# Four small rearrangements in a fused hybrid decoder layer: conditioning sums, one weight load, key scores, a table load

**Profiler page.** One profiled execution on the slowest core, in us unless ns is written; L12 is line 12 of the kernel. 1 busy time (PEld: TensorE's weight loads), 2 busy tenths in 40 slices (PEclk: granted clock), 3 DMA queues, 4 the chain that ended last, 5 costly groups with the idle time before them and its releaser, 6 DMA issues.

```text
span 1844.0 us, 39370 instructions
## 1 busy us (share of the span) xinstructions
PE 1736.2 (94%) x16252; PEld 1537.9 (83%) x16252; DVE 1088.0 (59%) x1711; ACT 364.4 (20%) x767; POOL 345.2 (19%) x491
## 2 busy tenths in 40 slices
PE   4799999999999799997994999999999999999998
PEld 2599998667567466766994999999999999999997
DVE  1333566445345355447778776677666676667775
ACT  0333544433123134442003000000000000000001
POOL 0000010233333124523116210011000110011511
PEclk8799999988789799999997999999999999999998
DMA  9777743856755725554451654655545554545531
GB/s 361 265 286 289 274 166 132 325 179 203 262 164 200 251 79 154 162 175 143 159 161 46 182 167 154 176 153 174 167 153 155 166 180 145 179 148 173 168 107 52
DMA packets 259243, 333.70 MB, mean 181 GB/s; under 512 B 29922, under 2 KB 198402, under 8 KB 258378
## 3 DMA queue, kind: packets, MB, share of 16 engines
q1 hardware_dynamic: 255026, 324.28, 53.9%
q0 software_dynamic: 3072, 3.15, 0.6%
q10 hardware_dynamic: 978, 3.82, 0.6%
HBM read 323.65 MB, written 7.57 MB: 180 GB/s over the span
## 4 chain that ended last, share of the span: by engine, by line
PE 84%; DVE 6%; DMA 5%; ACT 3%; issue 2%; SPq 0%; POOL 0%; POOLq 0%; DVEq 0%; ACTq 0%
PE bank L1293 16%; PE bank L1295 16%; PE bank L1294 16%; DMA slab<-in_w_ada_dram 4%; PE bank L1367 3%; PE bank L1311 3%; PE bank L1312 3%; PE bank L1313 3%; PE bank L1776 2%; PE bank L1261 1%; PE bank L1562 1%; PE bank L1690 1%; PE bank L1794 1%; PE bank L1694 1%; PE bank L1549 1%
## 5 line engine op out<-in xcount | busy, mean ns | idle before, releaser
L1293 PE MATMUL bank<-arena_hi 128*128 128x288 f32 x2256 | 670.0, 297 | 8.8 <-DVE hT_lo L1976 5.5
L1295 PE MATMUL bank<-arena_hi,slab_lo 128*128 128x288 f32 x2256 | 665.3, 295 | 0.0
L1293 PEld LDWEIGHTS bank<-arena_hi 128*128 128x128 f32 x2256 | 424.5, 188 | 9.8 <-DVE hT_lo L1976 5.8
L1295 PEld LDWEIGHTS bank<-arena_hi,slab_lo 128*128 128x128 f32 x2256 | 426.5, 189 | 0.0
L1294 PE MATMUL bank<-hT_lo,arena_hi 128*128 128x288 f32 x1232 | 365.2, 296 | 0.0
L2446 DVE TENSOR_TENSOR slab_lo<-slab,arena_hi 128x2048 fp32r<-128x2048 f32 x144 | 351.4, 2441 | 4.9
L2445 DVE CAST arena_hi<-slab 128x2048 fp32r<-128x2048 f32 x144 | 178.0, 1236 | 262.9 <-PE bank L1295 262.9
L1294 PE MATMUL bank<-arena_hi 128*128 128x288 f32 x1024 | 302.1, 295 | 0.0
L1294 PEld LDWEIGHTS bank<-hT_lo,arena_hi 128*128 128x128 f32 x1232 | 233.1, 189 | 0.1
L1294 PEld LDWEIGHTS bank<-arena_hi 128*128 128x128 f32 x1024 | 192.2, 188 | 0.0
L825 POOL TENSOR_TENSOR arena<-arena 128x288 f32<-128x288 f32 x64 | 67.2, 1051 | 640.1 <-ACT arena L1196 639.3
(11 more groups left out here) (396 smaller groups left out, 2117.5 us busy)
## 6 DMA issues: line engine op xcount, KB each, us to landing
slab<-in_w_ada_dram SPq DMA_DIRECT2D x48, 2048.0 KB, 9.2
slab<-in_w_up_dram SPq DMA_DIRECT2D x32, 2048.0 KB, 10.6
slab<-in_w_down_dram SPq DMA_DIRECT2D x32, 2048.0 KB, 8.3
slab<-in_w_in_dram SPq DMA_DIRECT2D x14, 2048.0 KB, 8.9
slab<-in_cache_latent_dram SPq DMA_DIRECT2D x128, 128.0 KB, 2.3
slab<-in_w_out_dram SPq DMA_DIRECT2D x8, 2048.0 KB, 9.1
slab<-in_w_in_dram SPq DMA_DIRECT2D x2, 1792.0 KB, 8.2
xT<-in_cache_krope_dram POOLq DMA_DIRECT2D x96, 32.0 KB, 2.3
```

Source lines behind the costliest of these rows:

```text
L1293: pe.matmul(b[0:w, 0:NTOK], w_hi[:, k, 0:w], x_hi[:, k, :], start=(k == 0), stop=False)
L1295: mm = pe.matmul(b[0:w, 0:NTOK], w_lo[:, k, 0:w], x_hi[:, k, :], start=False, stop=(k == KT - 1))
```

**Starting point.**

- time, median of 3 runs: 1829.5 us (1827.53 to 1836.16)
- time of the profiled execution: 1845.72 us
- its span: 1844.0 us
- granted TensorE clock, mean: 0.95
- PE busy / DVE / ACT / POOL: 94% / 59% / 20% / 19%
- chain that ended last: PE 84%, DVE 6%, DMA 5%, ACT 3%
- 366 to 436 us: clock, DMA share: 0.87, 0.71
- 436 to 505 us: 0.80, 0.58
- 567 to 636 us: 0.88, 0.61
- 636 to 705 us: 0.87, 0.39
- 705 to 850 us: 0.99, 0.58

**Computes.**

```python
def _layer(x, c, pos, S0, prev, attend, p):
    mod = jax.nn.silu(c) @ p['w_ada'] + p['b_ada']          # 2048 x 12288
    sh1, sc1, g1, sh2, sc2, g2 = jnp.split(mod[:, None, :], 6, axis=-1)
    h = x * (1.0 + sc1) + sh1
    proj = h @ p['w_in']
    o_r, S, last = _rwkv_group(proj[..., :N_SHIFT], prev, S0, p)
    q_lat, q_rope, lat, kr = _mla_project(proj[..., N_SHIFT:], pos, p)
    ctx = attend(q_lat, q_rope, lat, kr)
    ...

def _latent_attend(q_lat, q_rope, lat, kr, q_pos, k_pos):
    s = (jnp.einsum('qhr,kr->hqk', q_lat, lat)               # rank 256
         + jnp.einsum('qhd,kd->hqk', q_rope, kr)) * scale    # rank 64
    ...

    q_lat = jnp.einsum('bthn,rhn->bthr', q[..., :MLA_NOPE], p['w_uk'])
```

**Modification.** Late conditioning products: before, the four column groups of the array held partial sums over different k, each 512 columns wide, and a product with a selection matrix added the four; now each column group holds the whole sum of its own 128 columns, so the copy is 128 columns wide and one transpose turns it. The load of w_uk is issued before the last pair's state stores, not behind them. In the key scores the rope products of rows 0 to 63 and 64 to 127 alternate, ahead of all latent products, and one wait moves up with them. A one-element square root is put on ScalarE in the last pair.

```diff
@@ -598,12 +598,12 @@
             for n, (h0, nh) in enumerate(((0, 5), (5, 3))):
                 sp.wait_ge(ada_mm, N_ADA + N_LATE - 1 + n)
                 sp.dma_start(quv[n][:, :, 0:nh * QH], qup[:, :, h0 * QH:(h0 + nh) * QH]).then_inc(slab_in[(QUP + n) % RING], 16)
-            states_out(PAIRS - 1)
             s = WUK % RING
             wait_free(WUK)
             sp.wait_ge(e_t, 12 * PAIRS)
             sp.dma_start(ring[s][:, 0:2 * MH * NOPE].rearrange("p (k c) -> p k c", k=2),
                          a["mla_w_uk"][0].rearrange("(k p) h n -> p k (h n)", p=P)).then_inc(slab_in[s], 16)
+            states_out(PAIRS - 1)
             sp.wait_ge(state_out, 16 * 9 * PAIRS)
             sp.dma_start(w_uv, a["mla_w_uv"][0].rearrange("(k p) h n -> p k (h n)", p=P)).then_inc(uv_in, 16)
 
@@ -976,7 +976,7 @@
             def late_copy(g, b):
                 act.wait_ge(ada_mm, N_ADA + 2 * g + 2)
                 act.wait_ge(ada_sum, N_EARLY + g - 1)
-                act.activation(part[:, g % 2, :], b[:, :], ACT.Copy).then_inc(ada_part, 1)
+                act.activation(part[:, g % 2, 0:P], b[:, 0:P], ACT.Copy).then_inc(ada_part, 1)
             late_copy(0, bank[7])
             for c in (1, 3, 5):
                 act.wait_ge(last_turned, c + 1)
@@ -1048,6 +1048,8 @@
                         elementwise(2 * i + 3)
                     if c == 3:
                         late_copy(group + 2, bank[6])
+                if i + 1 == PAIRS:
+                    act.activation(gnv[0:1, 0, 0:1], eps[0:1, 0:1], ACT.Sqrt)
                 if i:
                     act.wait_ge(state_out, i * (16 * 9))
                 pe_done(PE_SNT0)
@@ -1269,11 +1271,6 @@
                     tr = pe.transpose(bank[4 + u][:, m * P:(m + 1) * P], part[:, u % 2, m * P:(m + 1) * P], ident)
                 tr.then_inc(ada_sum, 1)
 
-            def group_turn(b, c0, v):
-                for m in range(4):
-                    mm = pe.matmul(b[:, c0 + 9 * m:c0 + 9 * m + 9], part[:, v, m * P:(m + 1) * P],
-                                   const[:, C_SEL:C_SEL + 9], start=True, stop=True)
-                mm.then_inc(ada_sum, 1)
             for q in range(4):
                 early_product(q)
             turn_parameters()
@@ -1357,15 +1354,16 @@
             kk_widen(0)
 
             def late_piece(L, x, b):
-                s, c, ks = LATE_SLOTS[L % 2], slice(256 * (x % 2), 256 * (x % 2) + 256), range(4 * (x // 2), 4 * (x // 2) + 4)
+                s = LATE_SLOTS[L % 2]
                 if x == 0:
                     pe.wait_ge(slab_in[s], late_ready(L))
                     if L % 2 == 0:
                         pe.wait_ge(mod_ready, N_EARLY + L // 2)
-                for k in ks:
-                    g, kk = 32 * (k % 4), (L % 2) * (KT // 2) + k
-                    mm = pe.matmul(b[g:g + 32, c], cT[:, 9 * kk:9 * kk + 32], half_slab[s][:, k, c],
-                                   start=(kk < 4 and x % 2 == 0), stop=(kk >= KT - 4 and x % 2 == 1))
+                for k in (2 * x, 2 * x + 1):
+                    kk = (L % 2) * (KT // 2) + k
+                    for g in range(4):
+                        mm = pe.matmul(b[32 * g:32 * g + 32, 0:P], cT[:, 9 * kk:9 * kk + 32], half_slab[s][:, k, g * P:(g + 1) * P],
+                                       start=(kk == 0), stop=(kk == KT - 1))
                 if x == 3:
                     mm.then_inc(ada_mm, 1)
 
@@ -1375,7 +1373,7 @@
 
             def late_turn(g, b):
                 pe.wait_ge(ada_part, N_EARLY + g + 1)
-                group_turn(b, 0, g % 2)
+                pe.transpose(b[:, 0:P], part[:, g % 2, 0:P], ident).then_inc(ada_sum, 1)
             late_slab(0, bank[7])
             kk_widen(1)
             late_slab(1, bank[7])
@@ -1782,16 +1780,16 @@
                 pe.wait_ge(sa_kr, m + 1)
                 if m:
                     pe.wait_ge(sa_copied, m)
+                if m >= 3 and m % 2:
+                    pe.wait_ge(sa_ctx_n, (m - 1) // 2)
+                for q in range(4):
+                    for e in range(2):
+                        pe.matmul(bank[5 + e][32 * q:32 * q + 32, 0:P], qrs[64 * e:64 * e + 64, seq[q]],
+                                  krS[64 * e:64 * e + 64, m % 2, q * P:(q + 1) * P], start=True, stop=False)
                 for e in range(2):
-                    b = bank[5 + e]
-                    if e and m >= 3 and m % 2:
-                        pe.wait_ge(sa_ctx_n, (m - 1) // 2)
-                    for q in range(4):
-                        pe.matmul(b[32 * q:32 * q + 32, 0:P], qrs[64 * e:64 * e + 64, seq[q]],
-                                  krS[64 * e:64 * e + 64, m % 2, q * P:(q + 1) * P], start=True, stop=False)
                     for r in range(2):
                         for q in range(4):
-                            mm = pe.matmul(b[32 * q:32 * q + 32, 0:P], qs[:, r, seq[q]], latS[:, m % 2, q, r * 256 + e * P:r * 256 + e * P + P],
+                            mm = pe.matmul(bank[5 + e][32 * q:32 * q + 32, 0:P], qs[:, r, seq[q]], latS[:, m % 2, q, r * 256 + e * P:r * 256 + e * P + P],
                                            start=False, stop=(r == 1))
                 if m % 8 == 7:
                     for part_ in range(3):
@@ -2110,7 +2108,7 @@
             def late_add(g, b):
                 G = N_G0 + g
                 dve.wait_ge(ada_sum, N_EARLY + g + 1)
-                dve.tensor_tensor(mod[:, 4 * G:4 * G + 4, :], b[:, 0:36].rearrange("p (k n) -> p k n", k=4),
+                dve.tensor_tensor(mod[:, 4 * G:4 * G + 4, :], b[:, 0:P].rearrange("p (k n) -> p k n", k=4)[:, :, 0:9],
                                   par[:, 4 * G:4 * G + 4].rearrange("p (k o) -> p k o", o=1).to_broadcast([P, 4, 9]), ALU.add).then_inc(mod_ready, 1)
             cos, sin = const[0:64, C_COS:C_COS + NTOK], const[0:64, C_SIN:C_SIN + NTOK]
```

**Estimate beforehand.** The prediction took TensorE to bound the kernel where the change acts (chain 84% PE, short DMA waits between). Its terms, 9 + 4.5 + 5.5 + 0.5, gave about 19 us, hence 1811 us, range 1798 to 1824.

**After the run.** The kernel now needs 0.57% less time.

The changed kernel takes 1821.88 us (median of 13 runs, 1816.11 to 1838.43) against 1831.68 us before (13 runs, 1825.49 to 1846.42): a ratio of 0.9943, 95% interval 0.992 to 0.9967. That is 10 us faster, where 19 were forecast.

The account below looks back on a forecast made before the run.

Parts of the forecast that it names:

- faster by over 0.5%: Whole kernel: the outcome class given chance 0.77, against 0.18 for within 0.5% and 0.05 for slower.
- late sums: Late conditioning products: turns save some 12 us of TensorE, copies about 1 us; part lost to w_ada waits, 9 us counted.
- key weights: TensorE's 4.7 us wait for w_uk: issued ahead of nine stores, the load lands in time or nearly, saving 4.5 us.
- key scores: Key scores: two rope segments become one, likewise latent; if row halves overlap, 16 blocks save about 0.35 us each, 5.5 us.
- early square root: Square root issued early on ScalarE in the last pair: worth 1 us at most.
- Nothing for the narrow products: Late products: twice as many matmuls of half the width stream as many columns as before, so no cost is counted.
- the rival of 27 ns a record: Late products: 1,024 added records cost 27 ns each, 28 us in all, then about 1838 us; chance of slower 0.05.

**Why the prediction was right in direction and twice too large.**

The forecast was 1811 us, 1798 to 1824; the measured 1821.88 us lies inside, near the slow end, with a gain of 9.8 us where about 19 were summed. The class that was called likeliest, faster by over 0.5%, came only just: 0.57%, with an interval of 0.33 to 0.8%.

**The main cause of the gain** is the part of the change beside the late sums: the kernel with that part alone (key weights ahead of the state stores, key scores alternating, early square root) took 1816.62 us against 1834.32 us before, a ratio of 0.9896 (0.9861 to 0.9931), and the one with the late sums alone 1834.01 us, 0.9985 (0.9959 to 1.0012). By the traces of the kernel before and the changed one, the way from the recurrence's end to the samples' attention fell from 75.6 to 69.9 us and that attention from 134.2 to 130.1 us: 5.7 + 4.1 = 9.8 us. That this equals the measured difference, 1831.68 - 1821.88 = 9.8 us, is in part luck: the two profiled executions lie 27 us apart as a whole, and 2.2 of the 5.7 us are less busy time of TensorE (65.2 to 63.1 us) in a stretch where the granted clock was 0.86 before and 0.93 after. How the parts split the gain is read from the traces alone; they were not run one by one.

**The clock has a share that the prediction did not reckon with.** In 19 runs of the kernel before, the eight with a mean granted clock of 0.957 or less took 1839.7 us in the median, the nine with 0.960 or more 1831.8 us; fitted over all 19, 0.01 of clock goes with 12 us. The median clock was 0.958 there and 0.966 with the late sums put back in the changed kernel. As an estimate from these numbers, some 10 of that kernel's 17.7 us go with the clock, and 7 or 8 are left for the waits and the key scores. Whether the change raises the clock, and how, no run settles.

**Key weights: forecast 4.5 us, measured 3.6 us of wait.** TensorE's wait for w_uk fell from 4.7 to 1.1 us. From the start of the recurrence's last ScalarE copy to the first turned piece of w_uk it took 644.5 - 632.9 = 11.6 us before and 622.0 - 616.1 = 5.9 us after. What is left is the load itself. In the chain of waits of the changed kernel (start us, us, what) it still starts at the end of the recurrence's last copy:

```profile
616.18 0.27 ACT arena L1063
616.45 0.02 issue
616.46 5.53 DMA slab<-in_mla_w_uk_dram
```

The nine stores no longer stand between, but the slot that w_uk is loaded to still belongs to the recurrence until that copy. The prediction had the load land "in time or nearly"; in the changed kernel it was nearly.

**Key scores: forecast 5.5 us, measured 4.1 us in the stretch.** The row halves do overlap: 16 rope records of both halves take 0.38 us where 8 of one half took 0.35 us. A block saves 1.84 - 1.39 = 0.45 us, 16 blocks 7.2 us, and TensorE's busy time in the stretch fell by 130.5 - 124.2 = 6.3 us. Some 2 us came back as idle time: 5.9 us after (130.1 - 124.2), 3.7 us before (134.2 - 130.5), 1.0 us of it a wait for key pages that was not there before. All six kernels that were run with the load of w_uk moved ahead and the key scores alternating show such a wait, 0.7 to 5.8 us, and the two without show none: a part of what these two changes saved ends at the next load.

**Late sums: forecast 9 us, measured nothing that the times resolve.** This is the step that failed. The prediction took TensorE's busy time in the turns, 12 us, and 1 us for the copies, and let go of only some 4 us, for longer waits for slabs of w_ada. The busy time left nearly as forecast, 16.6 to 5.4 us: an eighth of the records stayed, not a quarter, but longer ones (336 for 257 ns). Its place was taken by waiting, and in the recurrence TensorE's idle time is 26.4 us with the new sums and 14.3 us with the old ones, the rest of the code equal (clock 0.97 and 0.95). The new idle time has three heads:

- Slabs of w_ada, 8.2 for 5.0 us (with the groups ahead of the recurrence 10.5 for 8.1). Two slots hold the slabs and a load takes 9 us, so a TensorE that finishes sooner between two loads stands longer at the next.
- Issue, 9.5 for 0.6 us. These are gaps of up to 3.2 us in the midst of a run of matmuls. The next fence is the timeline of TensorE in the changed kernel around one of them (start us, us, engine, what; in brackets the idle time before):

```profile
519.81 0.62 PE L1365 MATMUL bank<-slab,arena 128*32 128x128 f32 x11
523.64 0.41 PE L1365 MATMUL bank<-slab,arena 128*32 128x128 f32 x5 [3.21 <-issue]
```

The DMA queues in that stretch, 519 to 523 us (queue: packets, MB, share of the 16 engines):

```profile
q1 hardware_dynamic: 767, 1.57, 102.4%
q8 instruction: 1, 0.02, 1.5%
```

A block of instructions of 0.02 MB arrives on its own queue while a slab of w_ada keeps all 16 DMA engines full, and TensorE stops eleven records into a piece of 16. Three other gaps (397.4, 459.8 and 585.0 us) have such a block in the stretch around them too. Over the recurrence there are 41 blocks, before 36, one for some 250 weight loads and matmuls of TensorE (10,441 and 9,073 records). The Trainium skill, "Runtime: NRT & Kernel Launch", section "Instruction fetch mechanics", says that the sequencer fetches its instructions in blocks of 16 KiB over its own DMA queue while it executes, and that the cost of crossing a block is mostly hidden. The trace agrees on the blocks' size (0.59 MB in 36 of them), but the cost was not hidden here.

That these gaps are late blocks is more than a coincidence in time. Count TensorE's instructions in the trace from its start, weight loads and its sequencer's own included: the four gaps stand after instructions 7617, 10177, 12737 and 15553, which lie 10, 10 and 11 times 256 apart, and two smaller ones (at 380.5 and 451.7 us) within one instruction of the same grid of 256. The six together are 8.8 of the 9.5 us, and each ended 1.3 to 1.5 us after the packet of a block had. Blocks start later where slab loads fill the DMA engines: a block's packet started 1.1 us (median of 13) after TensorE had crossed the last line of that grid where the DMA engines had been under 20% busy in the 1.5 us ahead, and 2.9 us after it (median of 21) where they had been over 90% busy; ahead of the four gaps it was 3.1 to 4.7 us. Issue idle went from 9.5 to 5.6 us when the late slabs were loaded by half, and to 4.4 us when the late products went back to half as many matmuls; neither alone ended it.

- The recurrence's own chain. TensorE arrived sooner at products that need a copy by ScalarE, and waited 4.1 us for them, not 2.6.

**Nothing for the narrow products: right by the record, wrong by the instruction.** A piece of 16 narrow records takes 0.57 us, as one of 8 wide ones does, and two pieces in a row take as long in the changed kernel (first line) as in the kernel before (second line; start us, us, what):

```profile
490.19 1.01 PE bank L1365 x32
```

```profile
624.77 1.00 PE bank L1367 x16
```

So the rival of 27 ns a record, 28 us in all, did not come about. What the prediction left out is that twice the matmuls also use up the instruction blocks sooner.

**What stays open.** With the slab waits away, and even with the added instructions away as well, the shorter turn brought no difference that the times resolve (0.9838 for both, intervals of about 0.003 to either side), although its idle time rose by only 4.2 of the 8.4 us removed. It is also not settled whether the late sums cost something: with them 0.9943, without them 0.9896, and the intervals overlap a little; multiplied, the ratios of the two parts alone would give 0.988, so the parts do not simply add. The granted clock hides such differences: with the same code in the recurrence (but for the early square root) one profile showed 0.87 there and another 0.95. The early square root was not run alone; before, a table load of 1.28 us stood on ScalarE ahead of the first square root of the GroupNorm, but ScalarE then waited 2.29 us more for VectorE, so the trace shows nothing gained by having the load earlier.

**What to carry to other kernels.**

Busy time that leaves the busiest engine counts only where the next wait on that engine does not end at a fixed time; ahead of a two-slot ring of 9 us loads, put down what a shorter filler leaves as more waiting, and ask for the waits of each stretch, not of the whole. Splitting matmuls in two keeps the streamed columns but doubles the instructions, and where weights fill the DMA engines the blocks of instructions can arrive late: gaps on "issue" that lie whole blocks of instructions apart are the sign. A load that is moved ahead of stores gains only up to the next thing that it waits for: look who frees its slot.

**What the runs showed of the hardware.**

TensorE can stand for 0.4 to 3.2 us in the middle of a run of matmuls with no semaphore to wait for. In these kernels such gaps lay at multiples of 256 instructions from one another, to within one, and ended 1.2 to 1.6 us after a 0.02 MB instruction block had arrived, whose start was later where 2 MB weight loads filled the DMA engines (2.9 for 1.1 us). Matmuls of K = 64 on the two row halves of the array overlapped: 16 records in 0.38 us, 8 in 0.35 us. The same code can show a granted clock of 0.87 or 0.95 over 250 us from one execution to the next, which moved this stretch by 18 us: one profile of each kernel does not tell a change of half a per cent.
